# RWKV pairs: 8x8 blocks by substitution on VectorE and two factor-four steps in place of six doubling levels, Grams first in the pair, the norm's tail in the next pair

## What was changed

The three smallest levels are replaced: the 8x8 diagonal blocks are cut out of `gb`, reduced to a compact tile, spread over all partitions by one product with a block mask (512 columns), and solved by substitution on VectorE in seven steps of two small operations. The other levels become two steps that each grow a block by four (8, 32, 128): transposes, one round of products for the step's matrix `nt`, three Horner rounds with it. The six level masks of GpSimd go; VectorE now makes three full-width masked tiles a pair instead of two. A Gram is now made for each head from its own 64 rows, 256 columns at a time, and the Grams come first in the pair. The tail of the norm of pair c is carried out inside pair c+1; the last pair's after the loop. The next pair's reciprocals and decayed operands are made between the scan's steps.

Constants and VectorE's part of a pair:

```diff
-LEVELS = 6
+STEPS = 2
+BASE = 8
...
-            for n in range(LEVELS + 1):
-                link(V.tensor_tensor(eq_tmp, eq_blocks[n + 1], eq_blocks[n], ALU.subtract))
-                link(V.tensor_tensor(level_mask[n], eq_tmp, tri2[:, 0:P], ALU.mult))
+            link(V.tensor_copy(block_mask, eq_blocks[3]))
+            link(V.tensor_reduce(row_pick, ident.rearrange("p (b i) -> p i b", i=BASE), AX.X, ALU.add))
+            for mask, n, far in [(step_mask[s], 2 * s + 3, 2 * s + 5) for s in range(STEPS)]:
+                link(V.tensor_tensor(eq_tmp, eq_blocks[far], eq_blocks[n], ALU.subtract))
+                link(V.tensor_tensor(mask, eq_tmp, tri2[:, 0:P], ALU.mult))
...
+            def inverse_norm(n, link, i):
+                tj = slice(i * P, (i + 1) * P)
+                V.reciprocal(rnorm[:, tj], rnorm[:, tj])
 
             def unit_kk(n, link):
 
-                link(V.reciprocal(rnorm[:, SEQ // 2:SEQ], rnorm[:, SEQ // 2:SEQ]))
-                done(dve, V.tensor_tensor(kkr, kkr, rnorm, ALU.mult), terms, n * 6 + 2)
+            def decayed_ar(n, half):
+
+                cols = slice(half * 2 * P, (half + 1) * 2 * P)
+                if half == 0:
+                    dve.wait_ge(exps_ready, n * 4 + 3)
+                V.scalar_tensor_tensor(a_t[:, cols], kkr[:, cols], -1.0, e_a[:, cols], ALU.mult, ALU.mult).then_inc(terms, 1)
+                V.tensor_tensor(r_t[:, cols], rkv[0][:, cols], e_r[:, cols], ALU.mult).then_inc(terms, 1)
+
+            def decayed_k(n):
+                dve.wait_ge(exps_ready, n * 4 + 2)
+                V.tensor_tensor(k_t, k2, e_b, ALU.mult).then_inc(terms, 1)
+
+            def decayed_b(n):
+                dve.wait_ge(kb_rk, n * 2 + 1)
                 V.tensor_tensor(b_t, kb, e_b, ALU.mult).then_inc(terms, 1)
...
+            def tail_variance(n, link):
+                dve.wait_ge(head_act, n * 2 + 1)
+                link(V.tensor_reduce(var, y_sq.rearrange("p (n v) -> p n v", v=RWKV_HEAD), AX.X, ALU.add))
+                V.tensor_scalar(var, var, 1.0 / RWKV_HEAD, 64e-5, ALU.mult, ALU.add).then_inc(head_norm, 1)
+
+            def tail_scale(n, link):
+                dve.wait_ge(head_act, n * 2 + 2)
+                link(V.reciprocal(var, var))
+                done(dve, V.tensor_tensor(y8s, y8s, var.unsqueeze(2).broadcast_to([P, 8, RWKV_HEAD]), ALU.mult), head_norm, n * 3 + 3)
...
+            def tail_bonus(n, link):
+                dve.wait_ge(act_pair, n + 1)
+                dve.wait_ge(bonus_ready, n + 1)
+                link(V.tensor_tensor(y_3, y_3, bonus, ALU.add))
+
+            def tail_gate(n):
+                dve.wait_ge(lora_read, n * 3 + (3 if isinstance(n, int) and n == PAIRS - 1 else 5))
+                V.tensor_tensor(ygT_t[:, bass.ds(n * SEQ, SEQ)], y_3, gate, ALU.mult).then_inc(dve_pair, 1)
...
+                def evict(n):
+                    j, h = n // 2, n % 2
+                    dve.wait_ge(gram_mm, c * 8 + n + 1)
+                    V.tensor_tensor(g_bk[:, :, j, h::2, :], bk[GRAM_BANKS[n % 4]].rearrange("p (o f t) -> p o f t", o=2, f=2),
+                                    t4, ALU.mult).then_inc(gram_ready, 1)
+
+                for n in range(4):
+                    evict(n)
                 shift(2, c)
...
+                link(V.tensor_tensor(z1_4, gb[:, :, 0:2, :], block8, ALU.mult))
+                link(V.tensor_reduce(compact, z1.rearrange("p (m b i) -> p m i b", m=8, b=P // BASE), AX.X, ALU.add))
+                V.tensor_tensor(small, compact.unsqueeze(2).broadcast_to([P, 8, BASE, BASE]), pick_rows, ALU.mult).then_inc(cut_ready, 1)
+                V.tensor_tensor(bm[0], gb[:, :, 0:2, :], step8[0], ALU.mult).then_inc(cut_ready, 1)
+                link(V.tensor_copy(sol, pick_init))
+                dve.wait_ge(nt_mm, c * 5 + 1)
+                spread = bk[5].rearrange("p (m k i) -> p m k i", m=8, k=BASE)
+                for k in range(BASE - 1):
+                    left = BASE - 1 - k
+                    link(V.tensor_tensor(term[:, :, 0:left], spread[:, :, k, k + 1:BASE], sol[:, :, k:k + 1].broadcast_to([P, 8, left]), ALU.mult))
+                    link(V.tensor_tensor(sol[:, :, k + 1:BASE], sol[:, :, k + 1:BASE], term[:, :, 0:left], ALU.add))
+                for q in range(2):
+                    V.tensor_tensor(gi[:, q * 512:(q + 1) * 512].rearrange("p (m b i) -> p m b i", m=4, i=BASE),
+                                    sol[:, 4 * q:4 * q + 4, :].unsqueeze(2).broadcast_to([P, 4, P // BASE, BASE]),
+                                    block_mask.rearrange("p (b i) -> p b i", i=BASE).unsqueeze(1).broadcast_to([P, 4, P // BASE, BASE]),
+                                    ALU.mult).then_inc(ginit_ready, 1)
+                V.tensor_tensor(bm[1], gb[:, :, 0:2, :], step8[1], ALU.mult).then_inc(cut_ready, 1)
+                if not first:
+                    tail_variance(c - 1, link)
                 if more:
...
-                for lv in range(1, LEVELS + 1):
+                def copy_h(s):
                     for q in range(2):
-                        dve.wait_ge(g_mm, c * 12 + 2 * (lv - 1) + q + 1)
-                        V.tensor_tensor(gi[:, q * 512:(q + 1) * 512], gi[:, q * 512:(q + 1) * 512], bk[5 + q], ALU.add
-                                        ).then_inc(g_ready, 1)
-                    if lv < LEVELS:
-                        copy_h(lv)
-                        if more and lv > 1:
-                            [exponents, scaled_k, inverse_norm, unit_kk][lv - 2](c + 1, link)
-
+                        dve.wait_ge(h_tr, c * 4 + 2 * s + q + 1)
+                        V.tensor_copy(hi[:, q * 512:(q + 1) * 512], bk[3 + q]).then_inc(h_ready, 1)
...
+                def sums(s, r):
+                    for q in range(2):
+                        half = slice(q * 512, (q + 1) * 512)
+                        dve.wait_ge(z_mm, c * 12 + s * 6 + r * 2 + q + 1)
+                        V.tensor_tensor([z1, z2, gi][r][:, half], gi[:, half], bk[[5, 3, 5][r] + q], ALU.add).then_inc(z_sum, 1)
+
+                copy_h(0)
+                if not first:
+                    tail_scale(c - 1, link)
+                for r in range(3):
+                    sums(0, r)
+                copy_h(1)
+                if more:
+                    exponents(c + 1, link)
+                    scaled_k(c + 1, link)
+                for r in range(3):
+                    sums(1, r)
+
+                if more:
+                    floor_norm(c + 1, link)
...
+                    if j == 0:
+
+                        if not first:
+                            dve.wait_ge(act_pair, c)
+                        link(V.tensor_copy(s_small[:, 49:52], pair_prm[:, bass.ds(c * 14 + 7, 3)]))
+                        V.tensor_scalar(r_ones, head_ones, s_small[:, 49:50], None, ALU.mult).then_inc(pair_prm_ready, 1)
+                    if j == 1 and more:
+                        decayed_k(c + 1)
+                    if j == 2 and more:
+                        unit_kk(c + 1, link)
+                    if j == 3 and not first:
+                        tail_gate(c - 1)
                     dve.wait_ge(u_mm, c * 4 + j + 1)
                     V.tensor_copy(u_sb, bk[4][:, 0:P]).then_inc(u_ready, 1)
+                    if j < 2 and more:
+                        inverse_norm(c + 1, link, 2 * j)
+                    if j == 2 and not first:
+                        tail_bonus(c - 1, link)
+                    if j == 3:
+                        dve.wait_ge(bonus_mm, c + 1)
+                        V.tensor_tensor(bonus, bk[7], rkv[2], ALU.mult).then_inc(bonus_ready, 1)
                         break
...
+                    if j < 2 and more:
+                        inverse_norm(c + 1, link, 2 * j + 1)
+                    if j == 2 and more:
+                        dve.wait_ge(y_mm, c * 4 + 2)
+                        decayed_ar(c + 1, 0)
+                if more:
+                    decayed_b(c + 1)
                 dve.wait_ge(y_mm, c * 4 + 4)
+                if more:
+                    decayed_ar(c + 1, 1)
+
...
```

TensorE's part:

```diff
-            def decay_lora(n):
-
-                mm(bk[7], lora_c[0], lo_wa, True, True).then_inc(lora_mm, 1)
-
-            def rate_lora(n):
+            def loras(n):
+
                 pe.wait_ge(shifted, n * 3 + 1)
-                mm(bk[0], lora_c[1], lo_wa, True, True).then_inc(lora_mm, 1)
...
+                def grams(j):
+                    tj = slice(j * P, (j + 1) * P)
+                    pe.wait_ge(terms, c * 6 + (4 if j < 2 else 6))
+                    if j >= 2:
+                        pe.wait_ge(gram_ready, c * 8 + 2 * j - 2)
+                    for of_k in range(2):
+                        for h in range(2):
+                            own = slice(h * RWKV_HEAD, (h + 1) * RWKV_HEAD)
+                            last = mm(bk[GRAM_BANKS[(2 * j + h) % 4]][:, of_k * 256:(of_k + 1) * 256],
+                                      (k_t if of_k else b_t)[own, tj], ar[own, :, tj], of_k == 0, of_k == 1)
```

(174 more changed lines are left out.)

231 lines of the change are left out of this document (93 added, 138 removed).

## The computation

```python
def _wkv7(r, decay, k, v, a_vec, b_vec):
    def step(state, inp):
        r_t, w_t, k_t, v_t, a_t, b_t = inp
        sa = jnp.einsum('bhvk,bhk->bhv', state, a_t)
        state = (state * w_t[:, :, None, :] + sa[..., None] * b_t[:, :, None, :]
                 + v_t[..., None] * k_t[:, :, None, :])
        return state, jnp.einsum('bhvk,bhk->bhv', state, r_t)
...
y = _wkv7(r_h, d_h, k_h, v_h, -kk, kk * a_h)
mean = jnp.mean(y, axis=-1, keepdims=True)
var = jnp.mean(jnp.square(y - mean), axis=-1, keepdims=True)
y = ((y - mean) * lax.rsqrt(var + RWKV_GN_EPS)).reshape(bsz, s, RWKV_WIDTH) * lnx_g + lnx_b
bonus = jnp.sum(r_h * k_h * r_k, axis=-1, keepdims=True) * v_h
y = y + bonus.reshape(bsz, s, RWKV_WIDTH)
return (y * g) @ w_o, v
```

## Where the time went without the edit

| | us |
|---|---|
| median of 3 runs | 2064.14 (2062.97 to 2068.3) |
| the profiled execution, own time | 2064.05 |
| its span | 2062.4 |
| PE busy in the span | 1786.2 (87%) |
| DVE busy | 761.7 (37%) |
| ACT busy | 448.1 (22%) |
| POOL busy | 295.7 (14%) |
| from 332 to 416, one pair: PE, DVE, ACT, POOL busy | 77.09, 49.24, 25.84, 23.11 of 84.00 |

### One profiled run, no edit

The page is one execution under the profiler, slowest core; times in us unless marked ns, Lnnn a source line. Parts: engine busy times, 40 slices in busy tenths (PEclk is TensorE's granted clock), DMA queues, the critical chain, the costliest instruction groups (busy, mean ns, idle before and its releaser), DMA issues.

```text
span 2062.4 us, 20287 instructions
## 1 busy us (share of the span) xinstructions
PE 1786.2 (87%) x7520; PEld 960.6 (47%) x7520; DVE 761.7 (37%) x1229; ACT 448.1 (22%) x660; POOL 295.7 (14%) x241
## 2 busy tenths in 40 slices
PE   6799899899998989999987999999387887888772
PEld 3375665766757645444443444444233333333331
DVE  5655564655656445565753000002310111111113
ACT  4233232332323123433331000001011111111111
POOL 0223232231332202110110000000100000000001
PEclk9999999999999999999999999999598888777886
DMA  4202102020010031322321232361599999999994
GB/s 117 93 11 81 62 20 81 3 78 20 10 31 21 1 112 64 100 82 70 92 61 41 72 82 71 81 245 50 202 351 395 400 398 407 401 397 399 398 399 160
DMA packets 144188, 317.60 MB, mean 154 GB/s; under 512 B 8986, under 2 KB 117756, under 8 KB 131356
## 3 DMA queue, kind: packets, MB, share of 16 engines
q1 hardware_dynamic: 136524, 291.41, 39.0%
q0 software_dynamic: 7584, 25.70, 3.5%
q10 hardware_dynamic: 48, 0.07, 0.0%
HBM read 289.30 MB, written 27.85 MB: 154 GB/s over the span
## 4 chain that ended last, share of the span: by engine, by line
PE 65%; DMA 16%; DVE 13%; issue 3%; ACT 2%; SPq 1%; POOL 1%; DVEq 0%; POOLq 0%; ACTq 0%
PE bank L1372 61%; DMA arena<-in_w_e 15%; DVE ymT L1020 2%; PE bank L1467 1%; PE bank L1435 1%; DVE arena L951 1%; DVE arena L979 1%; DVE arena L1011 1%; DVE arena L1191 0%; DVE arena L1067 0%; DMA ring<-in_w_in 0%; DVE arena L1128 0%; DVE arena L1125 0%; DVE arena L948 0%; DVE ygT L1349 0%
## 5 line engine op out<-in xcount | busy, mean ns | idle before, releaser
L1372 PE MATMUL bank<-arena,ymT 128*64 128x512 f32 (+2 forms) x2816 | 562.0, 497 | 52.1 <-DMA arena<-in_w_e 40.2
L1372 PE MATMUL bank<-hT,ring 128*128 128x512 f32 x1312 | 593.3, 604 | 7.9 <-DMA ring<-in_w_in 5.2
L1372 PEld LDWEIGHTS bank<-arena,ymT 128*64 128x64 f32 (+1 forms) x2816 | 288.4, 172 | 305.6 <-issue 281.6
L1372 PEld LDWEIGHTS bank<-hT,ring 128*128 128x128 f32 x1312 | 248.9, 194 | 301.8 <-issue 292.6
L1372 PE MATMUL bank<-arena 128*64 128x128 f32 (+2 forms) x1016 | 234.5, 410 | 22.3 <-DVE arena L1136 12.3
L1333 DVE COPY ymT<-bank 64x512 f32<-64x512 f32 x32 | 22.2, 693 | 460.0 <-PE bank L1372 460.0
L1372 PEld LDWEIGHTS bank<-arena 128*128 128x128 f32 (+1 forms) x1016 | 126.8, 179 | 122.0 <-issue 76.3
L504 POOL TENSOR_TENSOR ymT<-ymT,const 128x1024 f32<-128x1024 f32 x48 | 115.3, 2408 | 275.7 <-DVE ymT L1006 165.1
L1372 PE MATMUL bank<-ymT,ring 128*128 128x512 f32 x256 | 111.2, 592 | 0.0
L819 ACT ACTIVATE ymT<-bank 64x512 f32<-64x512 f32 x32 | 18.9, 592 | 419.1 <-PE bank L1372 419.1
L1213 DVE TENSOR_TENSOR arena<-arena,bank 128x512 f32<-128x512 f32 x8 | 5.5, 686 | 252.1 <-PE bank L1372 252.1
(11 more groups left out here) (294 smaller groups left out, 1473.9 us busy)
## 6 DMA issues: line engine op xcount, KB each, us to landing
arena<-in_w_e SPq DMA_DIRECT2D x96, 2048.0 KB, 14.9
ring<-in_w_in SPq DMA_DIRECT2D x82, 512.0 KB, 3.9
xs_d<-ygT SPq DMA_DIRECT2D x25, 512.0 KB, 6.1
ymT<-xs_d POOLq DMA_DIRECT2D x34, 256.0 KB, 11.4
arena<-acs_d SPq DMA_DIRECT2D x4, 2048.0 KB, 7.3
ring<-in_w_mamba_o SPq DMA_DIRECT2D x16, 512.0 KB, 3.7
xs_d<-ymT POOLq DMA_DIRECT2D x32, 256.0 KB, 7.9
ring<-in_w_rwkv_o SPq DMA_DIRECT2D x8, 512.0 KB, 3.7
```

The lines of the kernel that those rows point to most:

```text
L1372: return T.matmul(dst, lhsT, rhs, start=start, stop=stop, skip_group_check=True)
```

## Expected

TensorE was taken to bound nearly all of a pair; 12.4 + 5.1 - 0.85 = 16.6 us a pair, seven times, 116, and about 11 for the last: 127 us, 1937, put at 1935, range 1903 to 1965.

## On the chip

The edit saved 7.4% of the run time.

| | before | after |
|---|---|---|
| median, us | 2064.56 (2062.97 to 2068.3, 4 runs) | 1914.84 (1910.0 to 1918.49, 4 runs) |
| ratio | | 0.9261 (95%: 0.924 to 0.9282) |
| span of the profiled execution, us | 2062.4 | 1909.9 |
| PE, DVE, ACT, POOL busy in the span, us | 1786.2, 761.7, 448.1, 295.7 | 1640.0, 759.3, 399.6, 137.9 |
| from TensorE's first product of pair 0 to VectorE's last gate product, us | 79.88 to 742.4 | 78.9 to 591.5 |

The kernel is 149.7 us faster. All of it is in the pairs: their stretch shrank from 662.5 to 512.6 us, by 149.9. One pair took 83.5 us before (mean of five in a row, 83.0 to 84.1) and now 63.1 (from 333.9 to 397.0 us).

A forecast was written before the change was run, and what follows sets the result against it.

The forecast's parts named there:

- the largest term: Inverse between Grams and scan: 25.4 us for 36.1, and 1.7 less projection later, 12.4 us a pair saved.
- the term for the scan and the tail: Scan and norm's tail: 8.4 us shrink to 0.8 of wait and 2.5 of VectorE work, 5.1 us a pair saved.
- the terms for the start of a pair and for the inverse: Start: spreading product costs 0.85 us a pair; inverse: 25.4 us for 36.1, 12.4 saved with 1.7 less projection later.
- GpSimd's masks: Masks of 14.5 us a pair vanish, and with them what stretched VectorE's subtraction to 2.72 us; no separate saving in the sum.
- the two waits for VectorE that it allowed: In the inverse: 0.8 us for shifts before the first copies, 1.4 for exponents ahead of the second step's sums.
- TensorE stands still: End of a pair, kernel before: TensorE was taken as idle for 8.4 us while the norm's tail runs.
- VectorE's work between the scan's steps: In the scan: reciprocals and the tail's rest stand between its short steps, given 2.5 us a pair.
- the gate's copy: At the pair's end: the tail's 8.4 us shrink to the wait for this copy, 0.8 us.
- the spreading product: Product for the 8x8 substitution, charged as an added cost of 0.85 us a pair.
- a possible extra of up to 3.4 us: Grams: if the 64-row halves overlapped, up to 3.4 us a pair more would go; outside the 16.6 us sum.
- its small operations: 8x8 substitution: fourteen VectorE operations of about 0.2 us each, expected hidden with the masks behind some 7.7 us of TensorE.

## Afterwards

### Why the prediction was right in the total and wrong in its parts

The forecast was 1935 us in a range of 1903 to 1965; 1914.8 was measured, inside it. The forecast's sum was 127 us less, and 149.7 us less was measured. The direction and the largest term were right. That the total came out inside the range is in part luck: the term for the scan and the tail was 4.4 us a pair too high, and the terms for the start of a pair and for the inverse were 5.0 and 2.5 us too low.

**The main cause.** The kernel is faster mainly because TensorE, which bounds a pair, has less to do for the triangular inverse: that stretch fell from 36.1 to 22.9 us a pair, 13.2 of the some 20 us that a pair lost, about 105 of the 150 us over eight pairs. With four doubling levels put back above the substitution the stretch took 25.9 us and the kernel 1938.4 us (23.6 more than the changed kernel). So the two factor-four steps give 3.0 us a pair, and all else in this stretch 10.2. Most of that is the substitution, which takes the place of the first mask and of two full levels of 5.3 us each, 10.7 us. By the traces GpSimd's masks gave some 1.1 more and the two low-rank products, now of 64 rows each, 0.6 (1.06 us together for the 1.7 of two full ones), while the two projection steps and four transposes moved into the stretch took 2.2; these three are estimates from single pairs, no run isolates them. The prediction had 25.4 us for this stretch. It was 2.5 too high: the two waits for VectorE that it allowed, 0.8 and 1.4 us, hardly appeared (the second step's 34 products ran in one piece of 9.30 us), and it had the low-rank products at their old price.

**The step that failed: "TensorE stands still" for 8.4 us in the norm's tail.** The chain of waits ran through VectorE there, and the prediction took that for TensorE's idle time. In 405.90 to 414.30 us of the kernel before, TensorE was busy 5.12 of 8.40 us, with the gate's product, four projection steps and the tail's transposes, and idle 3.28. That work was not saved but stayed or moved into the scan and the inverse. The prediction booked 6.8 us for the scan and the tail (5.1, and 1.7 of projection moved to the inverse); the two stretches together went from 22.4 to 20.0 us, 2.4. The traces account for it: the gap of 3.3, two projection steps of 1.7 and transposes of 0.8 left, and the bonus product of 0.85, 1.6 of waiting and slower running in the scan and 0.9 of waiting for the gate's copy came in. For VectorE's work between the scan's steps the prediction had 2.5 us, 0.9 more than the 1.6 measured; 1.0 of these lies in the third chunk, where the tail's bonus sum took 1.63 us. For the gate's copy it had 0.8, which is right.

**The term that was missing: the start of a pair.** The prediction charged 0.85 us for the spreading product (the bonus product left this stretch, which it did not count) and gave nothing for the rest. The stretch lost 4.2 us, from two things. First the Grams: eight full-height products took about 7.0 us, the same columns as sixteen 64-row products now 3.84. This had been named as a possible extra of up to 3.4 us. It is shown that the two row halves overlap: with the same products issued four of one half and then four of the other, a group of eight took 2.96 us for 2.00 and the kernel 1929.9 us, 15.1 more. The Trainium skill states this on the page "TensorE: Matmul & The Clock Gate", Part 3 (packing small matmuls): products in different row groups of the array run at the same time. The trace agrees, in float32 and with two halves.

Second the clock: in the kernel before, at the seam read here, TensorE's granted clock was 0.50 (the lower of its two levels, 1.2 GHz of 2.4) for the first 1.7 us after the tail's gap and 0.80 on average for the next 3, so that twelve operand transposes took 2.2 us for 1.31 now, and the first eight projection steps 7.5 us, where the eight behind the Grams took 6.9. The seam of the pair before lost 1 us more, so this stretch understates the mean; over all pairs the clock cost some 15 us before and 1.7 now (estimated from the granted clock). The cause was tested: with the tail back in its own pair the kernel took 1946.5 us, TensorE waited 4.62 us, and the next eight Grams ran at a clock near 0.50 in 3.59 us; with that wait filled by five unused products it took 1933.9 us and they ran in 2.00. The same page of the Trainium skill, in the section "Loop structure matters more than you think", says that a stretch of idle TensorE lets its clock fall to half; the trace agrees. What the move of the tail is worth is thus 31.7 us in the changed kernel, of which filling the gap alone gives back 12.6. One fall is left unexplained: in one pair of the changed kernel the clock was 0.53 for 3.6 us behind waits of 0.80 and 0.26 us, while the same waits in the other pairs left it at 1.00.

**The substitution is hidden, but just.** The prediction put its small operations at about 0.2 us each (0.17 to 0.22 measured) and saw 7.7 us of TensorE's work to hide them behind (6.7 measured). The transposes of `gi` found it ready, so that was right; but VectorE follows with masks and shifts before it can make the step's first copies. With the fourteen operations done twice the kernel took 1952.5 us, 37.7 more: 3.5 us of waiting a pair and 1.7 us of lowered clock behind it. That the Grams now come ahead of the projections gives VectorE its time here; no run moved them back, so what this is worth stays open.

**GpSimd's masks** (14.5 us a pair) are gone as forecast, POOL being busy 137.9 us for 295.7. The prediction said that they had stretched VectorE's subtraction for the exponents but booked no time for it. The traces bear this out: it took 2.72 us in seven pairs with a mask running beside it, 0.69 in the one without and 0.69 in all pairs now. TensorE waited 1.35 us behind it, for 0.24 in other levels, which makes some 1.1 us a pair of the inverse's 13.2; no run removed the masks alone.

In sum a pair lost 13.2 (10.7 expected), 2.4 (6.8 expected) and 4.2 us (0.85 longer was expected): 19.8 for 16.6.

### What to carry to other kernels

When the chain runs through a helper engine, read the busy time of the bounding engine in the same stretch before calling it idle: only its gap can be won, what it does meanwhile must still be done somewhere. Small triangular blocks are cheap on VectorE while TensorE has other work, but count the whole run of that engine up to its next hand-over, as the room may be used up already. Issue products of half the rows by turns between the halves, and count a gap of TensorE with the slow products behind it.

### What the runs showed of the hardware

- A gap of TensorE costs more than its length: after 4.62 us without work the granted clock was 0.50 for 1.6 us and 0.55 over the next 3.0; filling the gap with products of no use made the kernel 12.6 us faster.
- The clock also fell behind shorter waits: after waits of 1.14 and 2.37 us with little but transposes and one projection step around them, it was 0.69 on average over the next 4 us, and once, in the changed kernel, 0.53 for 3.6 us behind waits of 0.80 and 0.26 us that left it at 1.00 in the other pairs. The length of the last gap alone does not tell whether it falls.
- Sixteen 64-row, 256-column float32 products take 3.84 us by turns between the row halves and 5.8 in blocks of four (two times 2.9 from the first to what follows it); TensorE's order, and that of the evictions with it, is all that differs.
- VectorE and GpSimd slowed each other where operations with two inputs in SBUF overlapped. The tail's bonus sum of 512 columns took 1.63 us; in the timeline a product of GpSimd ran from 387.52 to 388.79 us, the sum from 387.71 to 389.33, and GpSimd's second product, begun at 388.75, took 1.71 us for 1.27. With the tail in its own pair, away from GpSimd's products, the sum took 0.69 in all eight pairs and GpSimd's second product 1.27 (median). The operation's line in the kernel after and in the one with the tail put back (count, shortest, median and longest in ns, first and last start):

```profile
L1026 DVE TENSOR_TENSOR arena<-arena x8: 691/1618/1620, 196.7 to 590.1; 128x512 f32<-128x512 f32 x8
L1020 DVE TENSOR_TENSOR arena<-arena x8: 692/693/693, 148.7 to 622.9; 128x512 f32<-128x512 f32 x8
```

  The Trainium skill, page "SBUF — State Buffer", section "SBUF: two separate sides", states that the two engines share a port pair which one instruction holds for its whole length while the other waits. The trace agrees.
